# No filler matmuls on the identity while TensorE waits for a norm

## The edit

The 118 calls of filler matmuls are taken out of the program, with the function that makes them; in `pe_norm_end` the four quarters are then transposed in one call. The 20 matmuls on ones at the start of the program stay. Waits and all other instructions are as they were.

```diff
                                                src[:, i, (4 * h + k) * P:(4 * h + k + 1) * P], ident[:, :])
                 last.then_inc(n_turned, 1)
 
-        def keep_warm(b, n):
-
-            for _ in range(n):
-                mm(b[:, 0:P], ident[:, :], ident[:, :], start=True, stop=True)
-
-        def pe_norm_end(eng, ev, src, idle):
-
-            pe_norm(eng, ev, src, ((0, 0), (0, 1)))
-            keep_warm(bank[6], idle)
-            pe_norm(eng, ev, src, ((1, 0), (1, 1)))
-            keep_warm(bank[0], 9)
+        def pe_norm_end(eng, ev, src):
+
+            pe_norm(eng, ev, src)
 
         def pe_ffn(eng, f, rounds):
             u0 = U_FFN[f]
@@ -831,11 +823,10 @@
                         last.then_inc(mixed, 1)
             eng.wait_ge(v_start, 4)
             eng.wait_ge(s_start, 1)
-            pe_norm_end(eng, 0, x, 1)
+            pe_norm_end(eng, 0, x)
             pe_ffn(eng, 0, 0)
 
             pe_norm(eng, V_NORM, x, ((0, 0), (0, 1)))
-            keep_warm(bank[6], 14)
             eng.wait_ge(lo_done, U_V + 1)
             eng.wait_ge(x0_ready, 1)
             rows(U_V % SLOTS, acc, x_hi, x_lo, 0, 2, D, True, False, (0,))
@@ -881,16 +872,14 @@
             eng.wait_ge(o_copied, HEADS)
             pe_norm(eng, O_NORM, o1, ((0, 1), (1, 1)))
             eng.wait_ge(proj_copied, HEADS)
-            keep_warm(bank[4], 16)
             row_phase(eng, U_WO, 2, 2)
-            pe_norm_end(eng, 3, x, 10)
+            pe_norm_end(eng, 3, x)
             pe_ffn(eng, 1, 3)
-            keep_warm(bank[4], 30)
-            pe_norm_end(eng, 4, nbuf, 1)
+            pe_norm_end(eng, 4, nbuf)
             pe_mixer(eng)
             pe_gates(eng)
             row_phase(eng, U_WO2, 5)
-            pe_norm_end(eng, 5, nbuf, 10)
+            pe_norm_end(eng, 5, nbuf)
             pe_mlp(eng)
```

## The program it belongs to

```python
def first_block(x, ...):
    for i in range(DEPTH):                      # DEPTH = 2
        ...
            h = _multiscale_pool(x, pool_w[j], pool_scale[j])      # i = 0
        ...
            h = _diff_attention(x, w_qkv[j], w_o[j], ...)          # i = 1
        x = _layernorm(ALPHA * x + h, ln_mix_g[i], ln_mix_b[i])
        x = _layernorm(ALPHA * x + _swiglu(x, w_gate[i], w_up[i], w_down[i]), ln_ffn_g[i], ln_ffn_b[i])
    return x

def second_block(x, ...):
    for l in range(DEPTH_2):                    # DEPTH_2 = 1
        x = x + token_mixer(rms_norm(x, norm_mix_g[l]), w_in[l], ..., w_o[l], rel_bias)
        x = x + squared_relu_mlp(rms_norm(x, norm_mlp_g[l]), w_up[l], w_down[l])
    return rms_norm(x, final_norm_g)
```

## Where the time went without the edit

| what | value |
|---|---|
| median of 3 executions | 1019.3 us (1018.94 to 1019.58) |
| the profiled execution, its own time | 1018.74 us |
| span of the profiled execution | 1016.8 us |
| TensorE matmul busy | 993.0 us (98%), 6947 records |
| TensorE weight load busy | 915.3 us (90%) |
| VectorE busy | 627.9 us (62%) |
| ScalarE busy | 462.4 us (45%) |
| matmuls of the identity with itself | 236 records for 118 calls, median 275 ns |
| mean granted TensorE clock over the span | 0.997 |

### Profiler output for the unedited kernel

The page is one execution under the profiler, slowest core; times in us unless marked ns, Lnnn a source line. Parts: engine busy times, 40 slices in busy tenths (PEclk is TensorE's granted clock), DMA queues, the critical chain, the costliest instruction groups (busy, mean ns, idle before and its releaser), DMA issues.

```text
span 1016.8 us, 17137 instructions
## 1 busy us (share of the span) xinstructions
PE 993.0 (98%) x6947; PEld 915.3 (90%) x6947; DVE 627.9 (62%) x809; ACT 462.4 (45%) x598; POOL 38.9 (4%) x52
## 2 busy tenths in 40 slices
PE   9999999999999999999999999999999999999997
PEld 8999999988897899999998879899999889899986
DVE  3855455577786785545458477785776664555554
ACT  2543434344565434343434446564654454444442
POOL 2000001000002000000001000000000000000000
PEclk9999999999999999999999999999999999999999
DMA  8566666537642376555542754544565535556541
GB/s 286 184 229 197 199 224 202 200 124 218 173 150 91 117 249 194 177 192 180 189 153 65 214 158 125 156 135 125 167 206 180 193 125 175 198 170 202 169 161 42
DMA packets 142169, 175.26 MB, mean 172 GB/s; under 512 B 7089, under 2 KB 121178, under 8 KB 142118
## 3 DMA queue, kind: packets, MB, share of 16 engines
q1 hardware_dynamic: 138592, 165.50, 51.1%
q0 software_dynamic: 2560, 8.69, 2.6%
q10 hardware_dynamic: 966, 0.35, 0.1%
HBM read 173.43 MB, written 1.09 MB: 172 GB/s over the span
## 4 chain that ended last, share of the span: by engine, by line
PE 85%; DVE 6%; issue 4%; ACT 3%; POOL 1%; DVEq 0%; POOLq 0%; ACTq 0%
PE bank L478 84%; DVE w_lo L919 1%; DVE x_lo L1301 1%; ACT x_hi L949 1%; DVE arena L1290 1%; ACT w_hi L911 1%; PE bank L681 1%; ACT arena L941 1%; POOL rstd L1821 1%; DVE x_rows L1341 1%; DVE stats L1267 0%; POOL rstd L1768 0%; PE bank L581 0%; DVE x_rows L1728 0%; DVE x_rows L1355 0%
## 5 line engine op out<-in xcount | busy, mean ns | idle before, releaser
L919 DVE TENSOR_TENSOR w_lo<-raw,w_hi 128x2048 fp32r<-128x2048 f32 (+1 forms) x156 | 351.5, 2257 | 159.7 <-ACT w_hi L911 159.6
L478 PE MATMUL bank<-x_hi,w_hi 128*128 128x256 f32 x1520 | 432.6, 285 | 5.1 <-DVE x_lo L1301 2.2
L478 PE MATMUL bank<-x_hi,w_lo 128*128 128x256 f32 x1520 | 429.8, 283 | 0.0
L478 PE MATMUL bank<-x_lo,w_hi 128*128 128x256 f32 x1520 | 429.8, 283 | 0.0
L911 ACT ACTIVATE w_hi<-raw 128x2048 fp32r<-128x2048 f32 (+1 forms) x157 | 294.8, 1880 | 104.6 <-PE bank L478 95.0
L478 PEld LDWEIGHTS bank<-x_hi,w_hi 128*128 128x128 f32 x1520 | 290.3, 191 | 13.5 <-issue 8.0
L478 PEld LDWEIGHTS bank<-x_lo,w_hi 128*128 128x128 f32 x1520 | 290.4, 191 | 1.8
L478 PEld LDWEIGHTS bank<-x_hi,w_lo 128*128 128x128 f32 x1520 | 290.4, 191 | 0.2
L478 PE MATMUL bank<-w_hi,arena_r 128*128 128x512 f32 x608 | 174.2, 396 | 0.1
L478 PEld LDWEIGHTS bank<-w_hi,arena_r 128*128 128x128 f32 x608 | 112.1, 189 | 23.8 <-issue 0.5
L478 PE MATMUL bank<-w_lo,arena_r 128*128 128x512 f32 x304 | 96.7, 393 | 0.0
(11 more groups left out here) (150 smaller groups left out, 759.1 us busy)
## 6 DMA issues: line engine op xcount, KB each, us to landing
raw<-w_up SPq DMA_DIRECT2D x76, 512.0 KB, 4.6
raw<-w_down SPq DMA_DIRECT2D x76, 512.0 KB, 4.2
raw<-w_in SPq DMA_DIRECT2D x60, 512.0 KB, 4.5
raw<-w_gate SPq DMA_DIRECT2D x44, 512.0 KB, 4.8
raw<-w_qkv SPq DMA_DIRECT2D x24, 512.0 KB, 4.6
raw<-w_o SPq DMA_DIRECT2D x16, 512.0 KB, 4.2
table<-bias_vectors POOLq DMA_DIRECT2D x12, 256.0 KB, 4.8
raw<-w_pa SPq DMA_DIRECT2D x4, 512.0 KB, 4.4
```

The lines of the kernel that those rows point to most:

```text
L478: return nc.tensor.matmul(*a, skip_group_check=True, **k)
L919: last = nc.vector.tensor_tensor(o, i, h.bitcast(F32), ALU.subtract)
```

## A guess before measuring

The prediction took TensorE waiting for a norm as the limit around the change. Its sum was 1019.3 + 10.2 (clock falls) + 2.0 (transposes, cut recoveries) - 0.3 (late fillers) = 1031.2 us, predicted as 1031 us, range 1023 to 1040 us.

## Measured

Slower: a run takes 0.98% more time than it did.

| | before | after |
|---|---|---|
| median of 4 executions | 1019.4 us (1018.94 to 1019.58) | 1029.74 us (1028.1 to 1031.15) |
| ratio | | 1.0098, 95% interval 1.0082 to 1.0115 |
| span of the profiled execution | 1016.8 us | 1027.2 us |
| mean granted TensorE clock, profiled execution | 0.997 | 0.979 (all four: 0.976 to 0.981) |
| matmul busy | 993.0 us, 6947 records | 977.7 us, 6711 records |

The kernel became about 10 us slower, although TensorE is busy for 15 us less. The head of the page after, the three largest waits of TensorE (in total, how often, and the longest) with the same three before, and then (a view of its own) the clock in stretches of 2 us. In a row of stretches the columns are: the stretch, its length, busy time of PE, PEld, DVE, ACT and POOL (with records), granted clock, DMA share, GB/s.

What follows compares the result with a forecast made beforehand.

Steps and rivals of the forecast that it cites:

- The prediction's first step: At the norms, fillers end before what TensorE waits for, so removing them brings almost nothing; 0.3 us allowed in all.
- The idle stretches: Without fillers, TensorE idles 3.8 us ahead of the first projection and 7.3 us ahead of the transposes at event 4.
- all six places: Four norm ends, norm before V, output projection: clock falls onto real matmuls, 1.7 us lost at each, 10.2 us together.
- Transposes at the low clock and recoveries cut by the second gap of a norm: At the norms, transposes at low clock and recoveries cut by a second gap add an estimated 2 us.
- The way to the other side: Gaps except event 4's too short for falls, slow start hidden, late fillers given back: 1018.8 us; within 0.2%: 0.07.
- A flat price on idle: The follow-up runs' rival: idle of TensorE costs as such, about 0.40 us per us of added idle; no chance given.
- the clock's sums: The follow-up runs' totals under the theory that the loss is the clock's fall onto real matmuls; 1019 to 1022 us with half the fillers.

## Looking back

### Why the prediction was right

The main cause of the measured outcome is the granted clock of TensorE. In the profiled execution without the fillers it falls from 2.4 GHz to 1.2 GHz at five of the six places where a norm makes TensorE wait, and the matmuls of the projections behind them run at half clock for 22.9 us in all. The five places cost 9.8 us of the 10.4 us by which the profiled execution is longer: 1.57 us at the first norm end, 1.58 us at the output projection, 1.31, 2.79 and 2.57 us at the later norm ends. A matmul of the projection takes 0.21 us there, start to start, against 0.12 us at full clock.

- The prediction's first step was that the fillers end before what is waited for, so that removing them brings almost nothing (0.3 us allowed). This held. At the norm before the V projection, the only place of the changed kernel without a fall, the work came 0.24 us earlier. The idle of TensorE for the norms grew by 26.3 us and was not itself the loss: ahead of the V projection the same 2.70 us of idle cost nothing with the clock at 1.00, and 1.35 us with a fall, in a kernel that left out the fillers there and at the output projection alone.
- The idle stretches were to grow to 3.8 us ahead of the first projection and to 7.3 us ahead of the transposes at event 4, the norm end before the second block. Measured were 4.57 us (about 0.85 us of it because ScalarE had an early weight unit to round first) and 7.16 us.
- The clock was to fall at all six places and to cost 1.7 us at each, 10.2 us together. The mechanism was right; the two sizes were off and made up for each other, so that the sum came so near is partly luck. There were five falls, not six; they cost 1.3 to 2.8 us each, 9.8 us in all, since a low stretch did not always end after the first microseconds of work: at the last norm end the projection ran at half clock for 6.0 us. The fall of the kernel before, from which the 1.7 us came, ended while fillers kept TensorE busy.
- Transposes at the low clock and recoveries cut by the second gap of a norm were to cost 2 us more. The transposes cost about 0.5 us, at event 4 alone, and that is in the 9.8 us, as the longer recoveries are. So this term was partly a second count of the one before it.
- The way to the other side, gaps too short to bring the clock down, was true at the V projection only. Its 1018.8 us takes off 0.5 us for fillers that end late, where the sum allows 0.3 us.
- 0.85 us of the profiled difference are a weight unit that landed later, ahead of the first removed filler that could matter. It landed later too in two kernels whose first removed filler lies 200 us and more behind it, and the executions of the kernel before differ by more among themselves (1018.72 to 1022.94 us), so this is not put down to the change.

That the fall's place, and not the idle, is what costs is seen again in a kernel that kept only the 9 fillers between the last transposes of a norm end and its projection: at event 4, with the same 7.16 us of idle and a fall in it, the low stretch ended on those fillers, and the place cost 0.94 us, against 2.79 us in the changed kernel and 1.95 us in one that left out the fillers of event 4 alone. A flat price on idle, 10.4 us for 26.3 us or 0.40 us per us, came nearer than the clock in the totals of three of the four kernels with part of the fillers, because the clock's sums had the falls at too few places; it fails at the places, such as the V projection (2.70 us of idle, nothing lost) and the last norm end with half of the fillers (2.39 us of idle, 0.02 us lost).

The Trainium skill, page "TensorE: Matmul & The Clock Gate", section "HAM oscillation — how this bites in real kernels", reckons the penalty as the time at low clock times (1 - 1.2/2.4), half of it. The traces agree roughly, for the low time that lies on the projections: 9.4 us (the 9.8 us without the transposes) for 22.9 us, 0.41, and 0.43 to 0.44 by the two spacings of the projection's matmuls.

What decides whether a given gap brings a fall stays open. With half of the fillers the clock fell at the output projection, though its gap was 1.92 us, while at the last norm end, with two gaps of 1.07 and 1.32 us, it did not. The same page, section "What's actually happening", says that the monitor that sets the clock runs free of the kernel's start, so that the moment of a switch varies. The two outcomes at the V projection with the same gap are in line with that, but no run here shows the monitor.

### What to carry to other kernels

Where TensorE is the bound behind a wait, matmuls that do nothing can be worth their place if they end before what is waited for: here 118 of them were worth 10 us of 1030 us, since they kept the clock up, or took the low clock in place of real work. When such a wait shows up, read the granted clock over the next ten microseconds and the spacing of the matmuls there, and price the wait by real work at half clock (0.33 to 0.48 us per us in these traces), not by the idle. Half of the fillers gave back only part of the loss: that kernel took 1024.66 us, against 1020.26 us for the kernel before beside it, and at which places the clock fell couldn't be told from the length of the gap.

### What the runs showed that was not expected

- A gap of 2.70 us ahead of the V projection brought a fall in two kernels (the one without fillers at the V and output projections alone, and the one that kept only the 9 fillers ahead of each projection of a norm end) and none in the changed one, and a gap of 1.92 us brought one at the output projection with half of the fillers.
- Even at the first norm end with all its fillers a fall is not certain: the trace of the kernel before has one after a gap of 2.48 us, and that of the kernel without the fillers of event 4, hundreds of microseconds later, has none, with gaps of 2.49 and 2.35 us there. So the places of the falls in one trace are those of one execution.
- The fall can come after the gap. With the fillers left out at the V and output projections, the clock went down at V about 1 us after the matmuls had begun again (227.62 us, and the low part of the stretch from 228 to 230 us is 2 x (1 - 0.69) / 0.5 = 1.24 us), so that gap is paid by the work behind it. It isn't always so: at event 4 of the changed kernel the clock fell inside the gap, 2.1 us before its end.
- The landing of an early weight unit moved the start of the first norm end by 0.45 to 3.08 us between traces in which all earlier instructions are the same; between the six traces it is the largest difference that is not the clock.
